# Values of two strided attention groups as (P X) W, with the projection's blocks in a new order

### Which function is being tuned?

```python
# layer 0: h = rms_norm(x, g);  mixer A (gated MLP) and mixer B (dilated attention) side by side
proj = h @ w_in                                # 1024 -> 2*512 (u, v of mixer A) + 3*3*8*64 (q, k, v of 3 groups)
a = gelu(proj[..., :1024])                     # A: u * (causal W_s @ layer_norm(v) + b_s)
qkv = proj[..., 1024:].reshape(bn, s, 3, 3, 8, 64)
for g in range(3):                             # windows (128, 512, 2048) at strides (1, 4, 16)
    q = apply_rope(rms_norm(qkv[:, :, 0, g], q_g[g]), pos)
    k = apply_rope(rms_norm(qkv[:, :, 1, g], k_g[g]), pos)
    o, l = dilated_group_attention(q, k, qkv[:, :, 2, g], rate[g], window[g] // rate[g])
wts = softmax(stack(lses), axis=0)             # the groups merged: one softmax over the keys of all three
b_out = sum(wts[..., None] * stack(outs), axis=0)
x = x + concatenate([a_out, b_out]) @ w_out    # then a SwiGLU FFN (2816 wide)
# layer 1: a convolution mixer and a short gated convolution, w_out, then a SwiGLU FFN
```

### What was edited?

The values of the two strided groups (stride 4 and 16) are no longer stored. Instead of P (X W), (P X) W is computed: the rows of x, turned to tokens by classes and scaled by the row norm (`xn`), are multiplied by the turned probabilities of four heads at a time, for one 128-wide slice of the model dimension per step (`mix_x`, 16 steps). ScalarE and VectorE copy the result out with the norm's gain (`even_fill`, `odd_fill`), and two steps later it meets the value weights, which are read from their slots as float32 without splitting (`through_v`). The probabilities are divided by their sum before they are turned. The nearest group (stride 1) keeps its values (`weigh_near`). Attention's output comes out turned already. The blocks of the projection have a new order, and 20 grains are split in place of 28. The weight chunks of the two groups stay in their slots until the last steps.

```diff
-BLOCKS = [("v", 1), ("k", 1), ("u", 0), ("q", 1), ("q", 2), ("q", 0), ("k", 0), ("k", 2), ("gv", 0), ("v", 0), ("v", 2)]
+BLOCKS = [("k", 1), ("gv", 0), ("k", 2), ("u", 0), ("q", 1), ("q", 2), ("q", 0), ("k", 0), ("v", 0), ("v", 1), ("v", 2)]
-SPLIT_BLOCKS = [b for b, (kind, g) in enumerate(BLOCKS) if kind in ("v", "k", "gv")]
+SPLIT_BLOCKS = [b for b, (kind, g) in enumerate(BLOCKS) if (kind, g) in (("k", 0), ("k", 1), ("k", 2), ("gv", 0), ("v", 0))]
+V_BLOCKS = [block_of("v", 1), block_of("v", 2)]
-AFTER_HEAD = [c % RING for c in range(C_OUT - RING, C_OUT)] + [EXTRA_0, EXTRA_0 + 1, EXTRA_0 + 2, RING, RING + 1, RING + 2,
-                                                              EXTRA_0 + 3, EXTRA_0 + 4, EXTRA_0 + 5, EXTRA_0 + 6, EXTRA_0 + 7,
-                                                              EXTRA_0 + 8]
+V_FIRST, V_LAST = ([(2 * b + e) % RING for b in V_BLOCKS] for e in range(2))
+OUT_SLOTS = [c % RING for c in range(OWN_CHUNKS[-1] - 3, OWN_CHUNKS[-1] + 1)]
+AFTER_HEAD = OUT_SLOTS + [c % RING for c in range(OWN_CHUNKS[-1] + 1, 2 * V_BLOCKS[0])] + \
+    [RING, RING + 1, RING + 2, EXTRA_0 + 1, EXTRA_0 + 2, EXTRA_0 + 3] + OUT_SLOTS[0:2] + V_FIRST + V_LAST + \
+    [EXTRA_0, EXTRA_0 + 4, EXTRA_0 + 5, EXTRA_0 + 6, EXTRA_0 + 7, EXTRA_0 + 8] + OUT_SLOTS[2:4]
+    if _b in V_BLOCKS:
+        FULL[2 * _b], FULL[2 * _b + 1] = ("step_used", KD + 4), ("step_used", 2 * KD)
 # the queue of loads: when an extra slot may be filled
-                elif EXTRA_0 <= s < EXTRA_0 + 4:
+                elif EXTRA_0 + 1 <= s < EXTRA_0 + 4:
                     sp.wait_ge(*grain_free(GRAINS - 4 + s - EXTRA_0))
-                elif EXTRA_0 + 4 <= s < EXTRA_0 + 6:
-                    sp.wait_ge(scores_done, HEADS // 2 * (s - EXTRA_0 - 3))
-                elif s >= EXTRA_0 + 6:
-                    sp.wait_ge(pv_done, HEADS)
+                elif s >= EXTRA_0:
+                    sp.wait_ge(step_used, STEPS)
 # ScalarE
+            def copy_xn(n):
+                r, half = n // 2, slice(n % 2 * W, (n % 2 + 1) * W)
+                act.wait_ge(tr_done, tr_xn(n) + 1)
+                act.activation(xn[:, r, half], ps[:, tr_bank(tr_xn(n)), :], ACT.Identity, scale=rstd[:, r:r + 1])\
+                    .then_inc(xn_copied, 1)
             def prob_copy(hd):
+                z = ps[:, tr_bank(TR_HEAD + hd), :].rearrange("p (c r i) -> p c r i", c=4, r=CLASSES)[:, :, :, 0:Q // CLASSES]
                 act.wait_ge(tr_done, TR_HEAD + hd + 1)
-                act.activation(pT_of(hd), ps[:, tr_bank(TR_HEAD + hd), :], ACT.Copy).then_inc(pT_ready, 1)
+                act.activation(p0T[:, hd, :, :].rearrange("p a (r i) -> p a r i", r=CLASSES), z[:, 0:2], ACT.Copy)
+                act.activation(pT[:, hd], z[:, 2:4].rearrange("p g r i -> p r g i"), ACT.Copy).then_inc(pT_ready, 1)
+            def even_fill(s):
+                n = 2 * s
+                act.wait_ge(fill_done, n + 1)
+                if s >= 4:
+                    act.wait_ge(step_used, s - 3)
+                act.activation(yT_v[:, s % 4, 0:2].rearrange("p r h g i -> p (r h g i)"),
+                               ps[:, fill_bank(n), 0:2 * BATCH * 2 * Q // CLASSES], ACT.Identity,
+                               scale=vecs[:, V_AB + k:V_AB + k + 1]).then_inc(yv_even, 1)
 # TensorE
-            def weigh(hd):
-                pieces = pT_of(hd).rearrange("p (c q) -> p c q", c=4)
-                for a in range(2):
-                    pe.matmul(ps[:, PV[hd // 4], hc], pieces[:, a, :], v0[:, a, hc], start=(a == 0), stop=False, ...)
-                for g, v in ((1, v1), (2, v2)):
-                    for r in range(CLASSES):
-                        ins = pe.matmul(ps[sl, PV[hd // 4], hc], pieces[:, 1 + g, sl], v[:, r, hc], start=False, ...)
+            def weigh_near(p):
+                pe.wait_ge(pT_ready, 2 * p + 2 if p < 2 else HEADS)
+                for a in range(2):
+                    for e in range(2):
+                        hd = 2 * p + e
+                        pe.matmul(b_out(p, e), v0[:, a, HEAD * hd:HEAD * (hd + 1)], p0T[:, hd, a, :], ...)
+            def mix_x(s):
+                batch, k = s // KD, s % KD
+                n = BATCH * 2 * Q // CLASSES
+                for f in range(2):
+                    fill = 2 * s + f
+                    if fill in (6, 7):
+                        pe.wait_ge(softmax_in, HEADS)
+                    elif fill >= 2:
+                        pe.wait_ge(*fills_out(fill - (2 if fill < 6 else 4)))
+                    for rr in range(2):
+                        r = 2 * f + rr
+                        ins = pe.matmul(ps[:, fill_bank(fill), rr * n:(rr + 1) * n], xn[:, r, k * P:(k + 1) * P],
+                                        pT[:, BATCH * batch:BATCH * (batch + 1), r].rearrange("p h g i -> p h (g i)"), ...)
+                    ins.then_inc(fill_done, 1)
+            def through_v(s):
+                batch, k = s // KD, s % KD
+                pe.wait_ge(yv_even, s + 1)
+                pe.wait_ge(yv_odd, s + 1)
+                for g, b in enumerate(V_BLOCKS):
+                    w = raw(2 * b + k // 4)
+                    for p in range(2 * batch, 2 * batch + 2):
+                        for e in range(2):
+                            hd = 2 * p + e
+                            at = k % 4 * W + HEAD * hd
+                            ins = pe.matmul(b_out(p, e), w[:, at:at + HEAD], yT_v[:, s % 4, :, hd % BATCH, g, :], ...)
+                ins.then_inc(step_used, 1)
 # TensorE's order from attention on
+            pe.wait_ge(kq_scaled, len(KQ_TILES))
+            gated_row(0)
             score_pair(0)
+            gated_row(1)
+            score_pair(1)
+            gated_row(2)
+            turn_probs(0)
+            turn_probs(1)
+            gated_row(3)
+            score_pair(2)
+            weigh_near(0)
+            turn_probs(2)
+            turn_probs(3)
+            score_pair(3)
+            weigh_near(1)
+            for s in range(STEPS):
+                mix_x(s)
+                if s >= 2:
+                    through_v(s - 2)
+                if s < 4:
+                    turn_probs(4 + s)
+                elif s in (5, 6):
+                    weigh_near(s - 3)
+            through_v(STEPS - 2)
+            through_v(STEPS - 1)
```

More of the change, by code:

```diff
@@ L205 @@
 SCORE = (6, 7)
-PV, STAT = (3, 2), 4
+B_OUT, STAT = (2, 5), 4
+BATCH = HEADS // 2
+STEPS = 2 * KD
+FILLS = 2 * STEPS
 S_G0, S_Q, S_GV = 4, 6, 9
@@ L257, in build @@
         with ExitStack() as head:
+            with ExitStack() as probs:
+                p0T = alloc(probs, "p0T", [P, HEADS, 2, Q])
             xg = alloc(head, "xg", [P, KD, 2, T], F32R)
@@ L261, in build @@
                 xT = alloc(start, "xT", [P, KD, T])
+            with ExitStack() as mixed_x:
+                yT_v = alloc(mixed_x, "yT_v", [P, 4, CLASSES, BATCH, 2, Q // CLASSES])
             kT12 = alloc(head, "kT12", [P, PAIRS, 2, T])
             kT1, kT2 = kT12[:, :, 0, :], kT12[:, :, 1, :]
-            v1 = alloc(head, "v1", [P, CLASSES, W])
-            v2 = alloc(head, "v2", [P, CLASSES, W])
+            xn = alloc(head, "xn", [P, CLASSES, D])
             kT0 = alloc(head, "kT0", [P, PAIRS, N0])
@@ L434, in own_heads, with tr_xn @@
             return bass.AP(z.tensor, z.offset + P * (t - T_U), [z.ap[0], [W, GROUPS], [HEAD, 2], [1, HEAD]])
-        TR_MIX = len(KQ_TILES)
-        TR_A = TR_MIX + 1
-        def tr_kq(i):
[L442 to L446, removed]
+        TR_MIX = 4
+        TR_KQ = 2 * CLASSES + 1
+        TR_A = TR_KQ + 8
+        def tr_xn(n):
+            return n if n < 4 else n + 1
+        def tr_kq(i):
+            return TR_KQ + i + (i >= 8)
+        TR_HEAD = TR_KQ + len(KQ_TILES) + 1
+        TR_X1 = TR_HEAD + HEADS
+        TURN_BANKS = (5, 4, 5, 4, 4, 5, 6, 7, 4) + (5, 6, 7, 4, 4, 3, 4, 3) + (4,) + (5, 4, 5, 4, 5) + (4, 5, 4, 5, 5, 5, 5, 5)
+        assert len(TURN_BANKS) == TR_X1
         TR_H0 = TR_X1 + GROUPS
@@ L542, in _ @@
                      [:, at:at + W], piece_loaded[k])
-            for c in range(2, OWN_CHUNKS[0]):
-                chunk(c)
+            chunk(2)
+            load(ident[:], mats_d[:, 0, :], ident_loaded)
+            chunk(3)
+            load(rope[:, 0:6, :], rope_d[:, 0:6, :], rope_loaded)
+            load(qkg[:], qkg_d, qkg_loaded)
+            for j in range(COLS):
+                load(rope[j * G:(j + 1) * G, 6:9, :], rope_d[0:Q, 6, :].rearrange("(r t) c -> t r c", r=GROUPS), rope_loaded)
+            chunk(4)
+            load(rows[:], rows_d, gmlp_loaded)
+            load(sguw[0:Q], sguw_d, gmlp_loaded)
+            load(wmask[0:Q], wmask_d, gmlp_loaded)
+            chunk(5)
+            sp.wait_ge(lo_ready, split_count(last_grain(1)))
             for i in range(4):
@@ L549, in _ @@
                          own_loaded[i])
[L550 to L558, removed]
+            for c in range(OWN_CHUNKS[-1] + 1, 2 * V_BLOCKS[0]):
                 chunk(c)
@@ L563, in _ @@
```

(248 more changed lines are left out.)

184 lines of the change are left out of this document (71 added, 113 removed).

### What did one profiled run look like?

How to read it: one execution, slowest core, us unless ns; L and a number is a source line. 1 busy time by engine, 2 the same in 40 slices (tenths; PEclk the granted TensorE clock), 3 DMA queues, 4 the chain that set the end, 5 groups by cost and what they waited for, 6 DMA issues and landing times.

```text
span 400.1 us, 8743 instructions; the slowest of 8 cores (392.5 to 400.1 us)
## 1 busy us (share of the span) xinstructions
PE 381.2 (95%) x3865; PEld 249.5 (62%) x3865; DVE 125.7 (31%) x285; ACT 109.5 (27%) x219; POOL 62.0 (15%) x89
## 2 busy tenths in 40 slices
PE   6999999999999999999999999999999899999665
PEld 6999983389987899766556554465556553333111
DVE  2883137059258960132211010100248611000000
ACT  3763123174264530645210200110327310101000
POOL 1010007507407750000000000000019300000000
PEclk9899999999999999999999999999999899999999
DMA  7999999289994445899999999999999999999993
GB/s 178 314 315 301 297 282 334 106 269 309 333 330 152 174 156 210 232 329 308 290 315 326 331 328 341 330 337 334 330 333 326 315 335 332 338 339 329 343 316 113
DMA packets 22053, 116.11 MB, mean 290 GB/s; under 512 B 3392, under 2 KB 4640, under 8 KB 11392
## 3 DMA queue, kind: packets, MB, share of 16 engines
q1 hardware_dynamic: 21728, 115.20, 89.0%
q10 hardware_dynamic: 288, 0.36, 0.3%
HBM read 115.29 MB, written 0.26 MB: 289 GB/s over the span
## 4 chain that ended last, share of the span: by engine, by line
PE 86%; DMA 11%; DVE 1%; POOL 1%; ACT 0%; issue 0%; POOLq 0%; SPq 0%; DVEq 0%; ACTq 0%
PE ps L1127 30%; DMA slots<-w_all 11%; PE ps L1356 11%; PE ps L937 10%; PE ps L939 10%; PE ps L938 10%; PE ps L948 5%; PE ps L1318 4%; PE ps L1096 1%; PE ps L1388 1%; PE ps L1101 1%; PE ps L1081 1%; PE ps L1086 1%; POOL xT_g L654 0%; PE ps L999 0%
## 5 line engine op out<-in xcount | busy, mean ns | idle before, releaser
L937 PE MATMUL ps<-w_hi,xg 128*128 128x512 f32 (+1 forms) x172 | 69.6, 405 | 0.0
L939 PE MATMUL ps<-w_lo,xg 128*128 128x512 f32 (+1 forms) x172 | 68.1, 396 | 0.0
L938 PE MATMUL ps<-w_hi,xg 128*128 128x512 f32 (+1 forms) x172 | 68.1, 396 | 0.0
L1127 PE MATMUL ps<-slots,xT_g 128*32 128x256 f32 x1152 | 63.8, 380 | 0.3 <-DVE xT_g L1712 0.3
L1127 PEld LDWEIGHTS ps<-slots,xT_g 128*32 128x32 f32 x1152 | 36.6, 110 | 24.8 <-issue 0.8
L938 PEld LDWEIGHTS ps<-w_hi,xg 128*128 128x128 f32 (+1 forms) x172 | 47.2, 274 | 2.3
L937 PEld LDWEIGHTS ps<-w_hi,xg 128*128 128x128 f32 (+1 forms) x172 | 47.0, 273 | 2.5 <-issue 0.2
L939 PEld LDWEIGHTS ps<-w_lo,xg 128*128 128x128 f32 (+1 forms) x172 | 47.0, 273 | 2.4
L1522 DVE TENSOR_TENSOR w_lo<-slots,w_hi 128x1024 fp32r<-128x1024 f32 x24 | 33.2, 1397 | 20.0 <-ACT w_hi L669 19.8
L1356 PE MATMUL ps<-slots,x3T 128*64 128x512 f32 (+1 forms) x192 | 38.8, 559 | 0.0
L648 POOL TENSOR_TENSOR taps_pool<-cT,vecs 128x992 f32<-128x992 f32 x4 | 10.6, 2705 | 153.7 <-ACT cT L892 153.7
(11 more groups left out here) (167 smaller groups left out, 341.4 us busy)
## 6 DMA issues: line engine op xcount, KB each, us to landing
slots<-w_all SPq DMA_DIRECT2D x83, 1024.0 KB, 22.6
slots<-w_all SPq DMA_DIRECT2D x16, 768.0 KB, 22.1
slots<-w_all SPq DMA_DIRECT2D x18, 512.0 KB, 19.9
xT<-xT_d SPq DMA_DIRECT2D x8, 256.0 KB, 8.2
slots<-w_all SPq DMA_DIRECT2D x8, 256.0 KB, 8.4
v<-rows_d SPq DMA_DIRECT2D x1, 512.0 KB, 7.8
xres<-xres_d SPq DMA_DIRECT2D x4, 96.0 KB, 2.6
v<-sguw_d SPq DMA_DIRECT2D x1, 288.0 KB, 6.7
```

The source lines that it names most:

```text
L937: pe.matmul(o, x_hi, hi, start=first, stop=False)
L938: pe.matmul(o, x_lo, hi, start=False, stop=False)
L939: return pe.matmul(o, x_hi, lo, start=False, stop=last)
L1127: ins = pe.matmul(o, x[:, k, G * r:G * (r + 1)], columns_of(j), start=first, stop=last, skip_group_check=True)
```

### How long did it take before?

| what | value |
|---|---|
| median of 2 runs | 401.26 us (400.93 to 401.59) |
| the profiled execution, its time | 401.88 us |
| its span on the slowest core | 400.1 us (cores 392.5 to 400.1) |
| TensorE busy | 381.2 us, 95% |
| VectorE, ScalarE, GpSimd busy | 125.7, 109.5, 62.0 us |
| DMA | 116.11 MB, mean 290 GB/s |
| chain that ended last | TensorE 86%, DMA 11% |

### What was expected?

It took TensorE to bound the kernel until about 188 us, then the weights' transfers: attention ending near 181 us, 212 us for the remaining 70 MB and a tail of about 7 us give 400 us, range 389 to 410.

### Did it help?

Change in run time: +1.1%.

The kernel after takes 405.73 us (median of 11 executions, 403.9 to 408.35), the kernel before took 401.4 us on the same chip (median of 10, 399.91 to 402.42). The ratio is 1.0114, 95% interval 1.0089 to 1.0139: slower by about 1.1%. I had forecast 400 us and no change. The profiled execution took 405.8 us, its slowest core spans 404.0 us.

What follows compares the result with a forecast made beforehand.

Steps and rivals of the forecast that it cites:

- a shorter attention against loads that are held back: Whole kernel: attention ends about 7 us earlier, but held slots make DMA stand still sooner; time stays 400 us.
- attention's end: End of the attention part on TensorE: about 7 us earlier, near 181 us, after giving back 4 us.
- the two terms cancel: Whole kernel: loads take back much of the earlier finish of attention, leaving 400 us, the same as before.
- TensorE's sum: TensorE's work up to the end of attention: products removed against products added, some 11 us less.
- the first product: P X in the attention steps: 64 float32 products of 192 columns, two passes, 0.33 us apiece, 21 us added.
- The second product: Value weights in the attention steps: 128 products of 96 columns, 64-wide weights, two passes each, 14 us added.
- the near group: Weighing of the stride-1 group in attention: about 2.5 us of TensorE work added.
- The 32 turns of x: Added TensorE turns before the end of attention: 0.11 us each, 3.5 us.
- The bytes at the end of attention: Weights loaded when attention ends: only about 46 MB in at 181 us, remaining 70 MB at 330 GB/s take 212 us.
- the thinner cover: Attention part: shorter blocks cover splits, norms and softmax less well, ScalarE copies twice per head; 4 us given back.
- a tail of 7 us: End of the kernel, behind the remaining loads: about 7 us.

### Why was the prediction wrong?

I forecast no change at 400 us; measured were 405.7 us against 401.4, slower by 1.1%. The mechanism that I named, a shorter attention against loads that are held back, is the right one. The sizes of both terms were off, and both to the side that costs time.

**The main cause.** The kernel is slower because the change takes slots (the 1 MB buffers that the weights are loaded into) away from the loads until attention has ended. Two value-weight blocks stay in four slots and six further slots wait for the last of the 16 steps, so DMA runs out of places at 162 us and stands still for 18 us, while TensorE is busy. At the end of attention, at 184.0 us, 45.2 MB are in; the kernel before had 47.6 MB at that moment. Behind it the loads run at 0.33 MB per us to the end, and nothing makes up for what is missing. Two variants show it, on other chips and on cores with a granted clock of 0.97 or more. With two of the six slots given back after the sixth step, TensorE's work as it was, such cores ended 6.4 us earlier than those of the kernel after on the same chip (391.0 against 397.4 us), and the kernel after lost 4.0 us there to the kernel before. On a second chip they ended where those of the kernel before did (392.2 and 392.5 us). With three more slots held in the kernel before, and nothing else, such cores ended at 401.2 (two cores) instead of 392.5 us. The chain that ended last agrees: its last run of DMA grew from 35.8 to 63.0 us.

**The step that failed: attention's end, and with it the claim that the two terms cancel.** My sum had attention end 7 us earlier and the loads behind it take 7 us longer. In the slowest cores attention ended 4.2 us earlier (184.0 for 188.2 us) and the loads behind it took 8.1 us longer (213.1 for 205.1 us, up to the last product). So 2.8 us of the miss lie in attention's end and 1.1 us in the loads. In the mean of the eight cores attention ended 5.5 us earlier.

**TensorE's sum: the size of the first product.** I had TensorE work 11 us less up to the end of attention; it was busy 7.9 us less there (175.7 for 183.6 us). The lines of the new products, from 128 to 190 us (busy us, mean ns):

```profile
L1207 PE MATMUL ps<-tiles,xn 128*128 128x192 f32 x128 | 24.9, 337 | 0.0
L1225 PE MATMUL ps<-yT_v,slots 128*64 128x96 f32 x256 | 13.7, 252 | 0.0
...
L1192 PE MATMUL ps<-p0T,v 128*64 128x96 f32 x32 | 2.1, 252 | 0.0
```

The second product took 13.7 us (forecast 14) and the near group 2.1 (forecast 2.5). The first, P X, took 24.9 us and not 21: 0.187 us in the steady steps (1.50 us for eight records) for a record of 192 columns, where I had scaled 0.165 from turns of 128. Why it costs 13% more than its columns was not tried. The 32 turns of x took 5.4 us and not 3.5, some of them at a lowered clock. (Busy times of neighbouring groups overlap a little, so they add up to more than the 7.9 us leave room for.)

**The bytes at the end of attention.** I set them at 46 MB for 181 us, without counting the slots. They were 44.2 MB when the slots were full and 45.2 MB at 184.0 us. Two slots come free with the twelfth step, at 178.0 us, but bytes move again only between 180 and 182 us, and attention ends at 184.0: about one chunk fits.

**The waits and the clock.** I gave back 4 us for the thinner cover, and that was about right: TensorE was idle for 8.4 us up to the end of attention, where it was 4.6 us in the kernel before. TensorE's longest waits in the slowest core of the kernel after are these (us in total, times, longest):

```profile
PE ps L1248 <- POOL xn L672: 2.3, 1, 2.3
PE ps L1172 <- DVE nmax L1824: 1.7, 2, 1.3
PE ps L1014 <- DVE w_lo L1734: 1.6, 1, 1.6
PE ps L1159 <- DVE tiles L1714: 1.5, 1, 1.5
```

The mixing product waits for GpSimd's gain and bias, the second and fourth score pairs for the maxima, the first blocks for their splits and the row sums. What I put at nothing is the clock. Behind the waits at 29 and 63 us the granted clock falls: it is 0.66 in the mean from 30 to 40 us, where two stretches stand at 0.63 and 0.50, and 0.83 from 60 to 70 us. A product of 512 columns takes 0.63 us there instead of 0.40. By the Trainium skill's page "TensorE: Matmul & The Clock Gate", section "What's actually happening", a clock gate sets the rate by how busy the array has been; the trace agrees in that both low stretches follow a pause of TensorE. The kernel before had its own low stretch from 10 to 14 us (0.50 and 0.68; 0.84 in the mean from 10 to 20 us). By these averages the kernel after misses 3.4 and 1.7 us of full clock and the kernel before 1.6, so up to 3.5 us of attention's end are the clock's (an estimate). That is no small part of a loss of 4 us, and no run took it away. But attention still ended 4.2 us earlier than before: the loss needs the 8.1 us that the loads behind it took longer.

**Two scales.** The sum was made in spans (400 us against a span of 400.1 us before), and the metric was 1.8 us longer in both profiled executions. My number was too low by that much for this reason alone.

**What was right, and what was not tried.** The end is attention's end, plus the missing bytes at their rate, plus a tail of 7 us: 184.0 + 70.9 MB / 0.333 + 6.8 = 403.7 us, for a measured span of 404.0 us. The rate and the tail are read from the same trace, so this close fit is no test of the form. With the same two values the sum gives 397.1 us for the kernel before, whose span was 400.1 us, so it is good to about 3 us on a single core. A test is the variant in which 14 of the 16 steps lack the stride-4 group's second product. Its steps are 4.6 us shorter in all, and its cores at a full clock ended 5.4 us before those of the kernel after on one chip. On another, where the kernel after was not run, the gain is an estimated 3 us, from the kernel before there and the 4.0 us that the kernel after loses to it elsewhere. The new order of the blocks came together with the new products, and what it does by itself was not run.

### What carries over to other kernels?

Where loads run at their full rate from some point to the end, work out the bytes that are in at that point: the time is that point, plus what is missing, and a shorter computation ahead of it gains only what it does not hold back in buffers. A product that reads its weights straight from the load buffers keeps those buffers, and temporaries laid over further buffers keep these; free each with its own last reader and put the earliest free first in the queue (two buffers of 1 MB freed ten steps early were worth 6.4 us on one chip, about 4 us on another). And before a time is trusted for other chips, look at the granted clock: the same two kernels stood at 1.011 on one chip and at 0.944 on another.

### What I had not expected of the hardware

Chips differ in the clock that they grant to the same program. On the chip of the result nearly all cores had 0.97 to 1.00, in one execution of the kernel before and twelve of the kernel after. On the three others most executions of the kernel before had cores at 0.87 to 0.95, and its medians were 427 to 429 us. The kernel after was held back much less there. Its page on such a chip, and one core by stretches:

```profile
PEclk8899999999999999999999999999998788888888
```

```profile
280.00:320.00 40.00, 38.38 (x510) 22.71 (x504) 19.63 (x45) 14.45 (x48) 13.87 (x9) 0.84 1.00 342
320.00:360.00 40.00, 40.00 (x168) 13.42 (x166) 5.07 (x16) 2.67 (x5) 0.00 (x0) 0.81 0.99 335
360.00:400.00 40.00, 36.06 (x153) 12.32 (x149) 1.37 (x3) 1.67 (x3) 0.00 (x0) 0.81 0.80 273
```

Against that, the page of the kernel before with three more slots held, whose products are those of the kernel before, for a core with a clock of 0.88:

```profile
PEclk9998998888888888888889999999999778888888
```

Both kernels have a clock below 0.9 in the last quarter (0.81 in the stretches above). At a full clock TensorE waits for loads there, so it has slack. The kernel before's products have it from about 64 to 223 us as well (slices of 10.6 us), where TensorE is the bound. The Trainium skill's page "TensorE: Matmul & The Clock Gate", section "Seeing it yourself", describes a peak-current limiter that takes a whole die to 13/16 of 2.4 GHz when several of its cores run dense products. The 0.81 from 320 to 400 us agrees with 13/16; that the chip of the result shows no such stretch under the same program does not follow from it. Nor do the rows show a whole die at one clock: with three more slots held, the four cores of one die had 0.996, 0.992, 0.923 and 0.920. Why the changed kernel is spared there was not tried: it has 192 products of 512 columns less, but the order of blocks differs too.
